# A weight ring of 14 half-width blocks in place of 7, and a different order of the opening loads

### What does this kernel compute?

```python
def layer(x, mem_k, mem_v, conv_prev, pool_prev, pos, ...):      # D_MODEL 1024, two layers
    h = rmsnorm(x, norm_g)
    z = h @ w_in                                                 # 1024 x 11264
    hc, bc, cc, gc, hp, gp, q, ga, mc, mp, ma = jnp.split(z, idx, axis=-1)
    u = cc * hc                                                  # short convolution, width 3
    conv_br = (bc * (conv_w * shifted(u)) * jax.nn.silu(gc)) @ w_br_conv
    mixed = causal_multiscale_pool(p_ext, pos)                   # 4 groups, windows 2, 4, 8, 16
    pool_br = (einsum(mixed, pool_w) * pool_scale * jax.nn.silu(gp)) @ w_br_pool
    p = softmax(q @ mem_k.T * 256 ** -0.5)                       # 4 heads, 256 memory rows
    att_br = ((p @ mem_v) * jax.nn.silu(ga)) @ w_br_att
    merged = sigmoid(mc) * conv_br + sigmoid(mp) * pool_br + sigmoid(ma) * att_br
    return x + merged @ w_out, ...
# before each layer: k, v = split(rmsnorm(mem) @ w_kv); after both: rmsnorm(x)
```

### Which lines change?

A block of the ring is now 128 output columns (1024 x 128), the ring has 14 of them (the same bytes), and the host packs the weights to match. Convolution, merge and output projection take one column block at a time and free it after all tiles; attention, pooling and the memory's keys and values take two blocks where they took one. `pool_w` is one small block as before. The value projection writes each bank by two groups of 128 columns instead of one of 256. At the start the weight loads from the fifth block on wait for the first x tile, and so does the load of the second x tile, and what follows it in SyncE's queue. In the first of the four blocks of work the background loads of ck and cv are planned at the first attention step instead of before the third head.

```diff
-RING = 7
+RING = 14
     def kv_head(l, J):
-        w = blk(ins["w_kv"][l, J])
-        free([w], P.add("kvK", banks=2, pe=2, act=2, dve=2, l=l, J=J, w=w))
+        w = [blk(ins["w_kv"][l, 2 * J + q]) for q in range(2)]
+        free(w, P.add("kvK", banks=2, pe=2, act=2, dve=2, l=l, J=J, w=w))
...
-                    if bno == 0:
-                        sample_heads(l)
                 for h2 in pair:
-                    w_of[h2] = [blk(win(OFF_Q, h2)), blk(win(OFF_GA, h2))]
+                    w_of[h2] = [blk(win(off, 2 * h2 + q)) for off in (OFF_Q, OFF_GA) for q in range(2)]
...
                 if c:
                     att_C(k - 2, c)
+                if bno == 0 and k == 0:
+                    sample_heads(l)
...
-        for J in range(4):
-            w = [blk(win(off, J)) for off in (OFF_HC, OFF_CC, OFF_GC, OFF_BC)]
+        for j in range(8):
+            w = [blk(win(off, j)) for off in (OFF_HC, OFF_CC, OFF_GC, OFF_BC)]
             for t in tiles:
-                for jj in range(2):
-                    st = P.add("conv", ..., j=2 * J + jj, jj=jj, t=t, w=w)
+                st = P.add("conv", ..., j=j, t=t, w=w)
             free(w, st)
...
-        for J in range(4):
+        for j in range(8):
             for bi, (wb, off) in enumerate((("w_bc", OFF_MC), ("w_bp", OFF_MP), ("w_ba", OFF_MA))):
-                w = [blk(win(off, J)), blk(ins[wb][l, J])]
+                w = [blk(win(off, j)), blk(ins[wb][l, j])]
...
-        wring = sb("wring", [128, RING, KC, 256], BF16)
+        wring = sb("wring", [128, RING, 1024], BF16)
...
@@ gpsimd, weights()
+                    if issued == 4:
+                        w.wait_ge(dsem["x0"], of["xin"][0].f["done"])
-                    g.dma_start(out=wring[:, issued % RING, 0:nkc, :], in_=src.rearrange(...))...
+                    g.dma_start(out=wring[:, issued % RING, 0:src.shape[1]], in_=src)...
@@ sync, xin
                     if f["half"]:
                         w.wait_ge(dsem[key], f["done"] - 32)
+                    elif t is P1:
+                        w.wait_ge(dsem["x0"], of["xin"][0].f["done"])
```

More of the change, by code:

```diff
@@ L123, in make_plan, with blk @@
     blocks, freed = [], []
-    def blk(ap2d, nkc=8):
-        blocks.append((ap2d, nkc))
+    def blk(ap2d):
+        blocks.append(ap2d)
         freed.append(None)
@@ L190, in kv_head @@
     def kv_head(l, J):
-        w = blk(ins["w_kv"][l, J])
-        free([w], P.add("kvK", banks=2, pe=2, act=2, dve=2, l=l, J=J, w=w))
-        w = blk(ins["w_kv"][l, 4 + J])
-        free([w], P.add("kvV", banks=2, pe=2, act=2, dve=2, l=l, J=J, w=w))
+        w = [blk(ins["w_kv"][l, 2 * J + q]) for q in range(2)]
+        free(w, P.add("kvK", banks=2, pe=2, act=2, dve=2, l=l, J=J, w=w))
+        w = [blk(ins["w_kv"][l, 8 + 2 * J + q]) for q in range(2)]
+        free(w, P.add("kvV", banks=2, pe=2, act=2, dve=2, l=l, J=J, w=w))
         P.add("kvs", l=l, J=J, done=P.dma_done("kvst", 3))
@@ L222, in make_plan @@
     for bno, (half, l, sample) in enumerate(BLOCKS):
-        win = lambda off, k: ins["w_in"][l, off // 256 + k]
+        win = lambda off, j: ins["w_in"][l, off // 128 + j]
         tiles = [P0, P1] + ([S0] if sample else [])
@@ L312, in make_plan @@
         it = 0
-        for J in range(4):
-            w = [blk(win(off, J)) for off in (OFF_HC, OFF_CC, OFF_GC, OFF_BC)]
+        for j in range(8):
+            w = [blk(win(off, j)) for off in (OFF_HC, OFF_CC, OFF_GC, OFF_BC)]
             for t in tiles:
-                for jj in range(2):
[L317 to L328, removed]
+                st = P.add("conv", banks=4, pe=4, act=2, dve=6, pool=2, l=l, half=half, j=j, t=t, w=w)
+                s_hc, s_ue, s_sg = CONV_SLOTS[it % 4]
+                P.take(st, "hc", s_hc)
+                P.take(st, "ue", s_ue)
+                P.take(st, "sg", s_sg)
+                P.let_go(s_hc, ("conv", "dve", st.end("dve")))
+                P.let_go(s_ue, ("conv", "dve", st.at["dve"] + 4), ("conv", "pool", st.end("pool")))
+                P.let_go(s_sg, ("conv", "dve", st.end("dve")))
+                it += 1
+                if after:
+                    after.pop(0)()
+                bg(1)
             free(w, st)
@@ L342, in make_plan @@
                 if first:
-                    w = [blk(win(OFF_HP, g)), blk(win(OFF_GP, g)), blk(ins["pool_w"][l, g], 2)]
+                    w = [blk(win(off, 2 * g + q)) for off in (OFF_HP, OFF_GP) for q in range(2)] + [blk(ins["pool_w"][l, g])]
                 at0 = t.kind == "P" and half == 0 and t.col == 0
@@ L374, in make_plan @@
         it = 0
-        for J in range(4):
-            acc_of = {}
+        for j in range(8):
             for bi, (wb, off) in enumerate((("w_bc", OFF_MC), ("w_bp", OFF_MP), ("w_ba", OFF_MA))):
-                w = [blk(win(off, J)), blk(ins[wb][l, J])]
+                w = [blk(win(off, j)), blk(ins[wb][l, j])]
                 for t in tiles:
[L380 to L391, removed]
+                    st = P.add("merge", banks=2, pe=2, act=1, dve=1 if bi == 0 else 2, l=l, j=j, bi=bi, t=t, w=w)
+                    s_sg, s_acc = SG_SLOTS[it % 4], ACC_SLOTS[2 * tiles.index(t) + j % 2]
+                    P.take(st, "sg", s_sg)
+                    P.let_go(s_sg, ("merge", "dve", st.end("dve")))
+                    if bi == 0:
+                        P.take(st, "acc", s_acc)
+                    else:
+                        st.buf["acc"] = s_acc
+                    if bi == 2:
+                        P.let_go(s_acc, ("merge", "dve", st.end("dve")))
+                    it += 1
                 free(w, st)
-                if J == 3 and bi == 0 and bno == 0:
+                if j == 7 and bi == 0 and bno == 0:
                     P.add("mem", l=1, done=P.dma_done("mem"))
-                if J == 3 and bi < 2 and bno == 1:
+                if j == 7 and bi < 2 and bno == 1:
                     P.add("xpf", t=(P0, P1)[bi], done=P.dma_done("xpf%d" % bi))
-        w = [blk(ins["w_o"][l, J]) for J in range(4)]
+        w = [blk(ins["w_o"][l, j]) for j in range(8)]
         outs = {}
@@ L403, in make_plan @@
             for j in range(8):
-                st = P.add("out", banks=1, pe=1, dve=1, l=l, half=half, j=j, jj=j % 2, t=t, w=w[j // 2])
+                st = P.add("out", banks=1, pe=1, dve=1, l=l, half=half, j=j, t=t, w=w[j])
                 outs[t.col].append(st)
-                if t is P1 and j % 2 == 1:
-                    free([w[j // 2]], st)
+                if t is P1:
+                    free([w[j]], st)
                 final = bno == 3
@@ L463, in build_program @@
                         ("ck", [2, 16, 128, 2048]), ("cv", [2, 16, 128, 2048]), ("st_c", [2, 128, KC * 32]),
-                        ("st_p", [2, 128, KC, 240]), ("w_in", [2, 44, 128, 2048]), ("pool_w", [2, 4, 128, 512]),
-                        ("w_kv", [2, 8, 128, 2048]), ("w_bc", [2, 4, 128, 2048]), ("w_bp", [2, 4, 128, 2048]),
-                        ("w_ba", [2, 4, 128, 2048]), ("w_o", [2, 4, 128, 2048]), ("vecs", [128, NV]), ("ident", [128, 128])):
+                        ("st_p", [2, 128, KC, 240]), ("w_in", [2, 88, 128, 1024]), ("pool_w", [2, 4, 128, 512]),
+                        ("w_kv", [2, 16, 128, 1024]), ("w_bc", [2, 8, 128, 1024]), ("w_bp", [2, 8, 128, 1024]),
+                        ("w_ba", [2, 8, 128, 1024]), ("w_o", [2, 8, 128, 1024]), ("vecs", [128, NV]), ("ident", [128, 128])):
         ins[name] = nc.dram_tensor(name, shape, F32, kind="ExternalInput").ap()
@@ L528, in build_program, with wgt @@
         consts = es.enter_context(nc.semaphore("consts_dve"))
+        def wgt(i, kc):
+            return wring[:, i % RING, kc * 128:(kc + 1) * 128]
         def vcol(base, idx):
@@ L607, in mm, with project @@
                 return ins_
-            def project(st, out, block_no, cs):
+            def project(st, out, block_no):
                 t, h = st.f["t"], h_step(st.f["t"], st)
@@ L614, in project @@
                     w.wait_ge(sem[("nmul", "dve")], h.at["dve"] + kc + 1)
-                    ins_ = pe.matmul(out, wring[:, block_no % RING, kc, cs], hT[:, kc, t.col:t.col + t.n], start=(kc == 0), stop=(kc == KC - 1))
+                    ins_ = pe.matmul(out, wgt(block_no, kc), hT[:, kc, t.col:t.col + t.n], start=(kc == 0), stop=(kc == KC - 1))
                 return ins_
@@ L626, in _ @@
                 elif k == "kvK":
-                    r = f["w"] % RING
-                    w.wait_ge(*w_landed(f["w"]))
                     w.wait_ge(sem[("kvn", "dve")], ended("kvn", "dve", st))
@@ L631, in _ @@
                         b = bank(st, jj, "dve", at["dve"] + jj + 1)
-                        mm(b[:, 0:256], [(wring[:, r, kc, jj * 128:(jj + 1) * 128], memn[:, kc, :]) for kc in range(KC)]).then_inc(mine, 1)
+                        w.wait_ge(*w_landed(f["w"][jj]))
+                        mm(b[:, 0:256], [(wgt(f["w"][jj], kc), memn[:, kc, :]) for kc in range(KC)]).then_inc(mine, 1)
                 elif k == "kvV":
```

(38 more changed lines are left out.)

### Where does the old version spend its time?

How to read it: one execution, slowest core, us unless ns; L and a number is a source line. 1 busy time by engine, 2 the same in 40 slices (tenths; PEclk the granted TensorE clock), 3 DMA queues, 4 the chain that set the end, 5 groups by cost and what they waited for, 6 DMA issues and landing times.

```text
span 2170.8 us, 34125 instructions; the slowest of 8 cores (2143.8 to 2170.8 us)
## 1 busy us (share of the span) xinstructions
PE 1972.6 (91%) x11576; PEld 960.7 (44%) x11576; DVE 1045.5 (48%) x1916; ACT 603.1 (28%) x1264; POOL 249.9 (12%) x644
## 2 busy tenths in 40 slices
PE   2859879889999999989998999999999889889997
PEld 1434434434445544434444444444445444434443
DVE  1525444643345565743345655733355544573335
ACT  2523112311125511311135512211145212221112
POOL 1001212200001011200000011200000111210000
PEclk8989989989999999999999999999999989989998
DMA  9295676443436523454463543444453665753432
GB/s 199 38 150 82 103 132 113 88 90 70 78 79 117 117 53 61 75 95 78 92 142 68 166 78 64 80 85 77 78 97 67 109 126 96 143 90 66 78 69 83
DMA packets 72823, 204.60 MB, mean 94 GB/s; under 512 B 11216, under 2 KB 20176, under 8 KB 72400
## 3 DMA queue, kind: packets, MB, share of 16 engines
q0 software_dynamic: 48384, 169.89, 44.6%
q1 hardware_dynamic: 24272, 32.54, 5.1%
HBM read 358.50 MB, written 15.21 MB: 172 GB/s over the span
## 4 chain that ended last, share of the span: by engine, by line
PE 77%; DMA 12%; DVE 6%; issue 3%; ACT 2%; POOL 0%; DVEq 0%; SPq 0%; ACTq 0%; POOLq 0%
PE bank L615 49%; PE bank L606 25%; DMA wring<-w_in 5%; DVE scr L991 3%; DMA xT<-x_p 2%; DMA scr<-st_p 1%; DMA mgR<-ck 1%; PE bank L666 1%; DVE hT L922 1%; PE bank L645 1%; DVE xT L922 1%; DMA o_pls<-st_p 1%; DMA o_cvs<-cvSo 1%; DVE scr L994 1%; PE bank L731 1%
## 5 line engine op out<-in xcount | busy, mean ns | idle before, releaser
L615 PE MATMUL bank<-hT,wring 128*128 128x512 bf16 (+1 forms) x7040 | 1349.4, 347 | 61.2 <-DMA wring<-w_in 51.2
L615 PEld LDWEIGHTS bank<-hT,wring 128*128 128x128 bf16 x7040 | 598.8, 99 | 738.0 <-issue 110.8
L885 ACT ACTIVATE scr<-bank 128x512 f32<-128x512 f32 (+1 forms) x240 | 125.2, 523 | 550.3 <-PE bank L615 544.9
L1057 DVE TENSOR_TENSOR scr<-bank,scr 128x512 f32<-128x512 f32 (+1 forms) x160 | 95.6, 598 | 262.9 <-PE bank L606 262.9
L991 DVE TENSOR_TENSOR scr<-scr 128x526 f32<-128x526 f32 (+7 forms) x200 | 123.8, 619 | 78.3 <-DMA scr<-st_p 27.8
L606 PE MATMUL bank<-aC,wring 128*128 128x512 bf16 (+2 forms) x768 | 145.4, 336 | 4.6 <-DVE aC L905 4.6
L1083 POOL DMA_DIRECT2D wring<-w_in x176 | 94.3, 542 | 395.2 <-PE bank L606 202.8
L1055 DVE TENSOR_TENSOR scr<-bank,scr 128x512 f32<-128x512 f32 (+1 forms) x80 | 47.2, 597 | 178.6 <-PE bank L606 171.9
L606 PE MATMUL bank<-aP,wring 128*128 128x512 bf16 (+1 forms) x640 | 127.3, 342 | 0.0
L606 PE MATMUL bank<-aA,wring 128*128 128x512 bf16 (+1 forms) x640 | 127.3, 342 | 0.0
L606 PE MATMUL bank<-mgR,wring 128*128 128x512 bf16 (+1 forms) x640 | 116.4, 342 | 0.5 <-DVE xT L1068 0.5
(11 more groups left out here) (119 smaller groups left out, 1526.9 us busy)
## 6 DMA issues: line engine op xcount, KB each, us to landing
wring<-w_in POOLq DMA_DIRECT2D x176, 512.0 KB, 8.1
mgR<-ck POOLq DMA_DIRECT2D x32, 512.0 KB, 6.9
mgR<-cv POOLq DMA_DIRECT2D x32, 512.0 KB, 6.8
wring<-w_kv POOLq DMA_DIRECT2D x16, 512.0 KB, 8.8
xT<-x_p SPq DMA_DIRECT2D x8, 1024.0 KB, 21.1
wring<-w_bc POOLq DMA_DIRECT2D x16, 512.0 KB, 5.2
wring<-w_bp POOLq DMA_DIRECT2D x16, 512.0 KB, 5.3
wring<-w_ba POOLq DMA_DIRECT2D x16, 512.0 KB, 5.2
```

Of the source, the lines that this page charges most:

```text
L615: ins_ = pe.matmul(out, wring[:, block_no % RING, kc, cs], hT[:, kc, t.col:t.col + t.n], start=(kc == 0), stop=(kc == KC - 1))
L885: a.activation(out=sg[:, 0:n], in_=bk(st, 0)[:, 0:n], func=AF.Sigmoid).then_inc(mine, 1)
L1057: v.tensor_tensor(out=sg, in0=bk(st, 1)[:, 0:n], in1=sg, op=ALU.mult).then_inc(mine, 1)
```

### What were the times without the change?

| | before |
|---|---|
| median of 3 runs (lowest) | 2170.88 us (2165.14) |
| the profiled execution, its own time | 2172.3 us |
| span of its slowest core | 2170.8 us |
| TensorE busy, share of the span | 1972.6 us, 91% |
| VectorE / ScalarE / GpSimd busy | 1045.5 / 603.1 / 249.9 us |
| granted TensorE clock, core 3 | 0.960 |
| GpSimd's DMA queue (q0): packets, MB, share of 16 DMA engines | 48384, 169.89, 44.6% |
| weight loads w_in: count, KB each, median us to landing | 176, 512.0, 8.1 |

### What happened to the run time?

The edit saved 4.7% of the run time.

The change makes the kernel faster: the ratio to the kernel before is 0.9529, 95% interval 0.9502 to 0.9555, or 102 us of 2170.6. Two of the four runs (2116.26 and 2122.81 us) showed a lower granted clock on one die or both, and such runs are in the plain medians (here 2092.09 us) but not in the ratios; the other two took 2066.21 and 2067.92 us. The forecast was 75 us, with 2070 us as the lower end of the range: the direction held, the size was too small.

What follows compares the result with a forecast made beforehand. TensorE, busy 91% of the span, was taken to bound the kernel, its idle time being the gain: 46 + 4 + 19 + 10 = 79 us, less 4 held back, so 2171 - 75 = 2096 us, range 2070 to 2130.

Steps and rivals of the forecast that it cites:

- the term for TensorE's clock beside the weight waits: Convolution with sampled columns: granted clock 0.90 after the gaps; fewer gaps add 4 us of gain.
- the waits for the pooling sums: Pooling: the rest of TensorE's waits there stays, so no gain was counted.
- 4 us held back for new waits: Whole kernel: 4 us taken off the 79 us sum for new small waits.
- The opening: Kernel start: x comes some 20 us sooner, but eight half blocks the first projection needs now follow it; gain 10 us.
- The weight waits in convolution: Convolution with sampled columns: 14 narrow blocks, four held and ten fetched ahead, recover 46 of 49.4 us.
- The wait for ck: One 18.8 us wait: cache loads planned at the first attention step fill the DMA hole in 80-100 us; gain 19 us.
- the packets: GpSimd's queue: if half-size packets take nearly as long as whole, 44.6% nears 80%, about 2240 us; slower had chance 0.03.

Runs made afterwards that it cites:

- the ring alone: Kernel before with only the ring of 14 blocks of 128 columns and stages by single column blocks; opening loads and cache loads as before: 2094.13 us, ratio 0.9623.

### Why was the prediction right in direction and too small?

The kernel became 102 us faster (about 2068 us) where the forecast had 75 us (2096 us, at the least 2070). The steps that failed are the term for TensorE's clock beside the weight waits, taken at 4 us where about 15 were measured, and the waits for the pooling sums, taken as unchanged where 6 to 8 us went; 4 us held back for new waits were not needed either. The opening, the other way, was taken at 10 us and gave about 5.

**The weight waits in convolution: right.** I took 46 of 49.4 us: four wide blocks of seven were held, so the fourth of each group could not be fetched until the last group was done. With the ring of narrow blocks alone the waits for `w_in` fell from 51.2 to 0.6 us; when convolution held its blocks in pairs again, 36.0 us came back; a ring of eight wide blocks, which can hold four and fetch four, had at most 0.9 us. This is the main cause of the measured outcome: the ring alone made the kernel 82 of the 102 us faster (ratio 0.9623, interval 0.9551 to 0.9695), and of that 50.6 us are these waits. Letting convolution free its blocks only in pairs again, with the rest of the change in place, cost 62 us.

**The clock beside those waits: the term that was mis-sized, 4 us for about 15.** I took the granted clock of 0.90 in the convolution stage for a small addition. It is the second largest part of the ring's gain: TensorE's busy time fell by 15.4 us (1972.6 to 1957.2) with the ring alone, fell by as much (to 1957.1) with eight wide blocks, and with the whole change rose by 16.1 us when convolution held pairs again, for the same matmuls. Of the 15.4 us, 13.4 lie in the two stretches of the span that end with convolution with sampled columns. In 250-300 us, a stage with a gap of 7 to 8 us in every 45, the mean granted clock went from 0.90 to 1.00. A mean of 0.90 is a mixture of the clock's two levels, 1.2 and 2.4 GHz, which the profile shows as 0.50 and 1.00. Around the gap of 7.9 us before 236 us, in the kernel before (busy time, instructions, granted clock, DMA share and GB/s by stretch):

```profile
232.00:236.00 4.00, 0.00 (x0) 0.00 (x0) 0.00 (x0) 0.00 (x0) 0.00 (x0) 0.50 1.06 157
236.00:238.00 2.00, 1.92 (x5) 0.73 (x6) 0.00 (x0) 0.00 (x0) 0.00 (x0) 0.50 0.99 147
...
242.00:244.00 2.00, 2.00 (x11) 0.93 (x10) 0.00 (x0) 0.50 (x1) 0.64 (x2) 1.00 1.09 158
```

After the idle time TensorE starts the next group at the lower level and runs 5 matmuls in 2 us where it later runs 11. The trace of before had what was needed to size this. The same view of it over longer stretches:

```profile
300.00:350.00 50.00, 43.14 (x284) 21.22 (x283) 22.99 (x44) 10.07 (x19) 7.81 (x24) 0.90 0.55 97
...
1750.00:1800.00 50.00, 43.55 (x317) 21.71 (x316) 24.82 (x48) 10.47 (x20) 8.15 (x24) 0.93 0.60 106
```

The first convolution with sampled columns (165 to 355 us) ran at a mean of 0.91 and the last (1660 to 1853 us) at 0.96. Length times one minus the clock gives 17 and 8 us, so up to 25 us could come back, less the part that falls into idle time; I wrote 4. The Trainium skill, in "TensorE: Matmul & The Clock Gate", under "HAM oscillation — how this bites in real kernels", describes a like case: a wait for the next slice of data in every tile of a loop sends the clock to its lower level, so each tile starts slow and the toll is paid every time. The traces agree: the three gaps of 6.9 to 8.0 us from 228 us on stand with 0.90, those of 5.1 to 6.5 us in the last block of work with 0.93 to 0.97, and without them the same stage has 1.00.

**"The rest of the pooling waits stays": wrong by 6 to 10 us.** The waits for the pooling sums fell from 42.7 to 33.1 us with the ring alone and to 34.4 with the whole change, on the slowest cores; over the eight cores the median fell from 39.6 us to 33.4 and 33.2. They rose by 12.5 us when convolution held its blocks in pairs. Depth is not what removed them: with eight wide blocks and no wait for weights they were 41.8 to 46.2 us. In all three kernels in which convolution frees its blocks in wide groups, the chain of waits at the start of pooling holds a load of the sampled columns' state of some 20 us (19.55 before, 20.36 with pairs in convolution, 20.30 with eight wide blocks). Where single blocks are freed it holds none with the ring alone and with the whole change, and one of 10.3 us with the cache loads in their old place. With pairs this load stands behind a burst of eight weight loads. That the burst delays it is a reading of the chain; no run took the burst alone away.

**The wait for ck, the memory cache of the sampled sequences: right, about 20 us.** I took 19 for planning its loads earlier. With the cache loads put back to their old place a wait of 18.1 us came back and the span grew by 22 us; 3.3 us of the rest is busy time at a lower clock. The hole in the DMA's work was real and the loads filled the front of it: in 80-90 us the DMA share went from 0.01 to 0.34, while 90-100 us stayed empty (0.01).

**The opening: 10 us taken, about 5 found, and not by the path I gave.** The first x tile did come 21.6 us sooner, as forecast. But some 10 us of that came with the ring alone: over the eight cores the tile was first used at 45.7 to 49.5 us before and at 35.2 to 39.2 us with narrow blocks and the old order of loads. The two waits for x brought it 14 us further forward and did not start the first projection sooner: its median start is 56.7 us before, 46.1 us with the ring alone and 48.2 us with the whole change. All the weights of the memory's second head now follow x, and TensorE waits 15.8 us for the memory's weights. The two kernels that differ only in these waits still lie 5 us apart with either place of the cache loads (0.9623 and 0.9599; 0.9553 and 0.9529), each time within the intervals. Where these 5 us come from, if they are real, stays open.

**The 4 us held back for new waits, and the packets: not needed.** GpSimd's queue went from 48384 to 85248 packets and from 44.6% to 50.5% of the DMA engines. A packet takes 320 ns on average before (0.446 x 16 x 2170.8 us / 48384) and 196 ns after (0.505 x 16 x 2065.7 us / 85248). All the loads of that queue together take 8% more DMA time, not near double, and TensorE's waits for `w_in` were at most 2.7 us. The Trainium skill, in "DMA: Bandwidth & Descriptors", under "Bandwidth", advises transfers of 1 MiB or more for three quarters of peak; here the step from 512 KB to 256 KB a block, counted as written, cost those 8%, and the queue kept the DMA engines busy for half of the span, so the cost did not reach the end of the kernel.

By terms, for the ring alone: forecast 46 + 4 us, measured 50.6 + 15.4, with 9.6 us at pooling that had no term, and 5.0 us at the opening that came without the waits for x. What stays open is why narrow blocks shorten the opening and the waits at pooling: against eight wide blocks they are worth 10.5 and 11.6 us, and for pooling no run separates block size from the order of the steps.

### What carries over to other kernels?

Count a prefetch ring by what a stage holds against what is left to fetch ahead: seven blocks with four held could never have the next four ready, and either holding half as many bytes at a time, in the same memory, or an eighth block repaired it. When a stage has a regular gap on TensorE, look up the granted clock of the whole stage too: its length times one minus the clock bounds what comes back beside the gap; here the bound was 25 us and the measured part 13 to 15, almost a third of the 50.6 us of waits again. And moving a load ahead of others at a start that is bound by DMA moves the wait to what now comes later; look at the second thing that is needed, not only the first. Before a difference of some us at a start is read from one core, look at all of them: within one run the first projection started up to 8 us apart.

### What did the runs show of the hardware?

Halving the packets of GpSimd's weight loads from about 8 KB to about 4 KB read cost 8% of DMA time in that queue (320 to 196 ns a packet, the mean of all its packets). One 512 KB block more asked for ahead of x (eight for seven) left the first use of x where it was (44.9 to 50.8 us over the eight cores, 45.7 to 49.5 before), while the same bytes as seven wide blocks, asked for as fourteen narrow ones, brought it to 35.2 to 39.2 us. That SyncE's loads get a larger share beside smaller packets would explain it, but no run tests it.

After 7.9 us without work TensorE's granted clock was 0.50 and still so in the first 4 us of the next group, at half the rate of matmuls; gaps of 7 to 8 us in every 45 gave the stage a mean of 0.90.
